# Output product of the second model's layers in three passes of high and low parts, with the pairs of heads evicted by VectorE

## The chip, the cores and the metric

The kernel runs on one core of a Trainium2 chip. The metric is the device time of one execution in microseconds (us), as the median of repeated runs. The text names the engines TensorE (PE in the profile), VectorE (DVE), ScalarE (ACT), GpSimd (POOL) and SyncE (SP), whose queue issues nearly all the loads.

## The reference

Two small transformer models are run one behind the other. The first has one layer and is not touched here. The second has two layers, each of which mixes its 256 tokens in three ways, multiplies the mix by an output matrix, and then runs a mixture of 32 experts. Cut to what matters:

```python
def hybrid_layer(x, ...):
    proj = jnp.einsum('bsd,df->bsf', rms_norm(x, norm1_g), w_in)
    ya = mla_mixer(...)              # 8 heads of 64 columns, softmax attention
    yb = stick_breaking_mixer(...)   # 4 heads of 64 columns
    yc = pool_mixer(...)             # 256 columns
    mixed = jnp.concatenate([ya, yb, yc], axis=-1)       # 256 tokens x 1024
    x = x + jnp.einsum('bsm,md->bsd', mixed, w_out)      # the output product
    return x + hier_moe(rms_norm(x, norm2_g), ...)       # 32 experts, 100 MB of weights
```

All of it is in float32.

## The kernel before, in words

Everything is kept transposed, features on the 128 partitions and tokens in the columns. All weights are streamed from memory in chunks of 128 x 2048 floats (1 MB each), in one fixed order, by one queue on SyncE (`load(n)`, L652 on). A chunk goes to a slot of on-chip memory: six slots of a `ring`, and, for the experts' weights, 15 further places that the layer's own buffers leave free when they are done with (`G`, `w_ukv1`, `sq`, `xn`, `sm`, `mixT`, eight pieces of `arena`, one half of `sm_all`; in the last layer `hT` too). `moe_slots` gives the order of the places, `slot_open` says what has to be finished before the first load into each. Since the queue works in order, a load that waits for its place holds up all loads behind it.

A layer of the second model, as TensorE goes through it:

1. The input product. It is done in three passes: each weight is split into a high part that float32r holds exactly and the remainder (`split_layer`: a copy on ScalarE makes the high part, a subtraction on VectorE the low part), the rows likewise, and high x high, high x low and low x high are summed (`split_mm`, L1248).
2. The stick-breaking heads and the projections of the eight softmax heads (L1616 to L1654).
3. Attention over 16 units (two blocks of 128 queries times eight heads), 19 steps `j` long. In step `j` TensorE computes the scores of unit `j` (L1314), turns the probabilities of unit `j-2` (`turn`, L1325), in every second step multiplies two units by their values (`value_pair`, L1679), and, `beside` this, two or (from `j` = 13) one of the first 32 products of a 128 x 128 weight of the output matrix with 256 tokens (L1695). VectorE finds the maxima (L2084, L2090) and scales the probabilities (L2100, L2107); ScalarE takes the exponentials (L902), copies the turned probabilities (`save_T`, L923) and evicts each head's result (`save_o`, L934).
4. The other 32 products (`down`, L1260), chunks 2 and 3 of the output matrix. After each pair of output rows VectorE adds the residual (L2364) and sums squares that ScalarE makes (L1109, L2355, L2357).
5. The router, and then the experts: 8 quads with 12 chunks each, 96 chunks of 1 MB.

The output matrix has four chunks of 1 MB, `A_OUT2[l]` on. Before the change its products are plain float32 (each appears as two MATMUL records in the profile). The layer's 32 + 32 products sum in banks 0 to 3. Bank 4 and 5 hold the scores, 6 and 7 the turned probabilities and the values' results.

The order of the instructions on each engine is written out by hand. `steps(segment, (stage, lag), ...)` (L637) calls, in step `s`, each stage for unit `s - lag`, in the order in which the stages are listed.

## Time and profile before

| what | value |
|---|---|
| median of 3 runs | 1204.39 us (1203.93 to 1205.64) |
| the profiled execution's own time | 1202.97 us |
| its span, first to last instruction | 1201.2 us |
| PE busy / DVE busy / ACT busy | 1115.8 / 524.0 / 427.2 us |
| mean granted clock of TensorE | 0.963 of full speed |
| moved by DMA | 322.71 MB, mean 269 GB/s |

Busy time is that of the engine's instructions in the span. The two layers of the second model take from about 574 us to the end; layer 0's attention lies at 632 to 660 us and its experts at 683 to 884 us, layer 1's attention at 942 to 971 us and its experts at 994 us to the end. Times in the text are those of the profiled execution, counted from the start of its span.

### The profile page before, as it was taken

How to read it: one execution, taken by the hardware profiler on the slowest of the kernel's cores; microseconds unless marked ns; L12 is line 12 of the kernel's file. 1: busy time of each engine (PE TensorE's matmuls, PEld its weight loads, DVE VectorE, ACT ScalarE, POOL GpSimd, SP SyncE). 2: the span in 40 equal slices, each digit the busy share in tenths (PEclk: the TensorE clock that was granted, in tenths of full speed). 3: DMA queues.
4: the chain of work that ended last, by engine and by line, in shares of the span. 5: the costliest groups of instructions: out<-in, count | busy, mean ns of one | idle time of the engine just before them, and what ended most of it. 6: DMA issues, size and time to landing. Idle time of an engine off the chain costs nothing.

```text
span 1201.2 us, 18750 instructions
## 1 busy us (share of the span) xinstructions
PE 1115.8 (93%) x7880; PEld 858.8 (71%) x7880; DVE 524.0 (44%) x996; ACT 427.2 (36%) x764; POOL 40.7 (3%) x46
## 2 busy tenths in 40 slices
PE   7999999999999999999999979978789998997776
PEld 6999999988578999999987735533369775442221
DVE  5665545785653665654775401100047542010001
ACT  5443344543453444343456401000044643110001
POOL 0000000030010000000300000000004000000000
PEclk9999999999999999999999989988889999999886
DMA  9844452462303555455385699999996849999995
GB/s 357 326 172 171 173 175 104 175 228 94 140 1 137 214 187 198 177 179 194 119 326 235 229 420 421 420 420 421 421 396 253 357 156 409 420 421 421 420 421 236
DMA packets 45913, 322.71 MB, mean 269 GB/s; under 512 B 5384, under 2 KB 5640, under 8 KB 7808
## 3 DMA queue, kind: packets, MB, share of 16 engines
q1 hardware_dynamic: 44304, 314.71, 66.6%
q0 software_dynamic: 688, 3.69, 0.9%
q10 hardware_dynamic: 832, 3.05, 0.7%
q8 instruction: 66, 1.08, 0.4%
q14 instruction: 23, 0.19, 0.0%
HBM read 320.36 MB, written 3.16 MB: 269 GB/s over the span
## 4 chain that ended last, share of the span: by engine, by line
PE 74%; DMA 16%; DVE 5%; ACT 2%; issue 2%; SPq 1%; ACTq 0%; DVEq 0%
PE bank L1250 13%; PE bank L1252 13%; PE bank L1251 13%; PE bank L1832 6%; DMA ring<-in_stream 5%; DMA arena<-in_stream 5%; PE bank L1260 4%; PE bank L1811 3%; PE bank L1846 3%; DMA G<-in_stream 2%; PE bank L1304 2%; DMA sq<-in_stream 2%; PE bank L1695 2%; DMA w_ukv<-in_stream 2%; PE bank L1314 2%
## 5 line engine op out<-in xcount | busy, mean ns | idle before, releaser
L1250 PE MATMUL bank<-r_hi,w_hi 128*128 128x272 f32 (+1 forms) x928 | 266.0, 287 | 0.0
L1252 PE MATMUL bank<-r_hi,w_lo 128*128 128x272 f32 (+1 forms) x928 | 265.3, 286 | 0.0
L1251 PE MATMUL bank<-r_lo,w_hi 128*128 128x272 f32 (+1 forms) x928 | 264.9, 285 | 0.0
L1974 DVE TENSOR_TENSOR w_lo<-ring,w_hi 128x2048 fp32r<-128x2048 f32 x65 | 148.9, 2292 | 127.9 <-ACT w_hi L855 127.9
L855 ACT ACTIVATE w_hi<-ring 128x2048 fp32r<-128x2048 f32 x65 | 124.5, 1917 | 207.1 <-PE bank L1252 207.1
L1250 PEld LDWEIGHTS bank<-r_hi,w_hi 128*128 128x128 f32 x928 | 175.9, 190 | 0.2
L1252 PEld LDWEIGHTS bank<-r_hi,w_lo 128*128 128x128 f32 x928 | 175.9, 190 | 0.0
L1251 PEld LDWEIGHTS bank<-r_lo,w_hi 128*128 128x128 f32 x928 | 175.5, 189 | 0.1
L2478 DVE TENSOR_TENSOR arena<-arena,bank 128x256 f32<-128x256 f32 x16 | 6.7, 422 | 236.5 <-ACT arena L1145 236.5
L1145 ACT ACTIVATE arena<-bank 128x256 f32<-128x256 f32 x16 | 6.1, 384 | 260.1 <-PE bank L1832 260.1
L1832 PE MATMUL bank<-arena 128*32 128x512 f32 x360 | 57.7, 721 | 27.4 <-DMA arena<-in_stream 16.8
L1811 PEld LDWEIGHTS bank<-rstd,arena 128*128 128x128 f32 x512 | 60.1, 196 | 13.6 <-issue 13.3
L1811 PE MATMUL bank<-rstd,arena 128*128 128x128 f32 x512 | 63.1, 283 | 0.0
L1832 PEld LDWEIGHTS bank<-arena 128*32 128x32 f32 x360 | 10.0, 118 | 65.2 <-issue 35.8
L1832 PE MATMUL bank<-ring,arena 128*32 128x512 f32 x272 | 40.8, 702 | 8.5 <-DMA ring<-in_stream 8.5
L2483 DVE COPY G<-bank 128x512 f32<-128x512 f32 x16 | 11.1, 691 | 73.0 <-PE bank L1846 73.0
L1260 PE MATMUL bank<-mixT,ring 128*128 128x256 f32 x192 | 42.2, 381 | 0.0
L1260 PEld LDWEIGHTS bank<-mixT,ring 128*128 128x128 f32 x192 | 36.2, 190 | 5.4 <-issue 0.6
L1252 PE MATMUL bank<-hg_hi,ring_r 128*128 128x256 f32 (+1 forms) x136 | 38.6, 284 | 0.0
L1695 PE MATMUL bank<-mixT,ring 128*128 128x256 f32 x128 | 36.9, 382 | 0.0
L1252 PE MATMUL bank<-h_hi,w_lo 128*128 128x272 f32 (+1 forms) x128 | 36.4, 285 | 0.0
L1250 PE MATMUL bank<-h_hi,w_hi 128*128 128x272 f32 (+1 forms) x128 | 36.4, 285 | 0.0
(378 smaller groups left out, 1946.4 us busy)
## 6 DMA issues: line engine op xcount, KB each, us to landing
ring<-in_stream SPq DMA_DIRECT2D x153, 1024.0 KB, 5.1
arena<-in_stream SPq DMA_DIRECT2D x71, 1024.0 KB, 23.1
sm<-in_stream SPq DMA_DIRECT2D x17, 1024.0 KB, 25.4
G<-in_stream SPq DMA_DIRECT2D x10, 1024.0 KB, 22.4
w_ukv<-in_stream SPq DMA_DIRECT2D x10, 1024.0 KB, 23.4
xn<-in_stream SPq DMA_DIRECT2D x10, 1024.0 KB, 24.4
sq<-in_stream SPq DMA_DIRECT2D x10, 1024.0 KB, 25.3
mixT<-in_stream SPq DMA_DIRECT2D x8, 1024.0 KB, 25.0
```

The source lines that it names most:

```text
L855: copy(w_hi[:, q % 2, :], chunk((A_FFN1, A_FFN2)[f] + q), ACT.Copy).then_inc(S("w_hi_ready"), 1)
L1250: mm(dst, w_high, x_high, start=first, stop=False)
L1251: mm(dst, w_high, x_low, start=False, stop=False)
L1252: return mm(dst, w_low, x_high, start=False, stop=last)
L1260: return mm(y_half(d), w[:, f, P * d:P * d + P], src(2 * c + f), start=c == 0 and f == 0 and d % 2 == 0, stop=c == 3 and f == 1, skip_grou ...
L1304: ins = mm(bank[u - base][:, 0:T2], w[:, k, c0:c0 + P], hg2[:, k, 0:T2], start=(k == 0), stop=(k == KT - 1))
L1314: ins = mm(score_bank(u, g, m)[0:u["nq"], 0:u["L"]], lhs, rhs, start=(j == 0), stop=(j == len(parts) - 1))
L1695: ins = mm(y_half(d), down_view(A_OUT2[l] + c)[:, f, P * d:P * d + P], mixed(2 * c + f), start=n < 8 and d % 2 == 0, stop=False, skip_grou ...
L1811: ins = mm(bank[4 + half][:, P * kk:P * kk + P], x_tm[:, t, P * k:P * k + P], slots[:, s % 2, t, :], start=(t == 0), stop=(t == 1))
L1832: ins = mm(bank[6][CAP * e:CAP * e + CAP, :], xg[:, s % 2, k, CAP * e:CAP * e + CAP], w[:, e, :], start=(k == 0), stop=(k == KT - 1))
L1846: ins = mm(bank[4 + half][CAP * e:CAP * e + CAP, :], hs[:, f, CAP * e:CAP * e + CAP], w[:, e, :], start=(f == 0), stop=(f == 1))
L1974: V.tensor_tensor(w_lo[:, q % 2, :], chunk((A_FFN1, A_FFN2)[f] + q), w_hi[:, q % 2, :].bitcast(F32), ALU.subtract).then_inc(S("w_lo_ready" ...
```

## The change

The output product of both layers is done in three passes too. `mixT` gets a view in float32r that holds the high parts, the low parts (`mix_lo`) take the place of `xn`. The high parts of chunks 0 and 2 go to `w_ukv1`, that of chunk 1 to `G`, that of chunk 3 to the ring slot that chunk 0 has left; each low part replaces the chunk in its own slot. The two heads of a pair now share one bank (7), all turned probabilities go through bank 6, and VectorE evicts a pair with a cast and a subtraction (`low_pair`) in place of ScalarE's two copies. The pair's value products stand before the second of the two products beside them. Four slots of the experts' weights (`G`, `w_ukv1`, `xn` and the ring slot of chunk 0) are freed later, and the order of the slots is another.

```diff
-            order = ([S_AR + 1, ring_slot[4], S_AR, ring_slot[5], S_G, S_UKV, S_XN, S_SQ, S_SM] + [S_AR + j for j in range(2, 7)]
-                     + ring_slot[0:4] + [S_AR + 7, S_MIX, S_ROOT])
+            order = ([S_AR + 1, ring_slot[4], S_AR, ring_slot[5], S_SQ, S_SM] + [S_AR + j for j in range(2, 7)]
+                     + [S_G, ring_slot[1], S_AR + 7, S_UKV, ring_slot[2], ring_slot[0], ring_slot[3], S_XN, S_MIX, S_ROOT])
...
-            return bank[6 + g % 2] if u["kind"] == "m" else bank[4 + g % 2]
+            return bank[6] if u["kind"] == "m" else bank[4 + g % 2]
+
+        pair_bank = bank[7]
...
+            if j == S_G:
+                return [freed[A_OUT2[l] + 1]]
+            if j == S_UKV:
+                return [freed[A_OUT2[l] + 2]]
...
+            if j in (S_XN, S_MIX):
                 return [("y_ready", 8 * (3 + l) + 8)]
...
                 # ScalarE
+                split_out(l, 0)
+                split_out(l, 1)
...
-                steps(SEG_M[l], (save_T, 2), (save_o, 4), (exps, 0), (save_pool, 0))
+                def late_out(g):
+                    if g == SEG_M[l][1] - 1:
+                        split_out(l, 2)
+
+                steps(SEG_M[l], (save_T, 2), (exps, 0), (save_pool, 0), (late_out, 1))
+                split_out(l, 3)
...
                 # TensorE
-                    pe.wait_ge(S("aT_saved"), g - 1)
+                    pe.wait_ge(S("aT_saved"), g if u["kind"] == "m" else g - 1)
...
+                def out_part(c, f, d, first=False, end=False):
+                    hi, lo = out_hi(l, c)[:, f, P * d:P * d + P], out_lo(l, c)[:, f, P * d:P * d + P]
+                    k = (2 * c + f + 4) % KT
+                    x_hi, x_lo = mixT_r[:, k, 0:T2], mix_lo[:, k, :]
+                    mm(y_half(d), hi, x_hi, start=first, stop=False, skip_group_check=True)
+                    mm(y_half(d), hi, x_lo, start=False, stop=False, skip_group_check=True)
+                    return mm(y_half(d), lo, x_hi, start=False, stop=end, skip_group_check=True)
...
-                pe.wait_ge(S("stick_saved"), SH * l + 1)
+                mix_ready(1)
...
+                    if j >= 4 and j % 2 == 0:
+                        value_pair(g - 4)
                     if count == 2:
                         beside(n + 1)
                     n += count
-                    if j >= 4 and j % 2 == 0:
-                        value_pair(g - 4)
-                down(A_OUT2[l], 2, 4, mixed, lambda k: [("o_saved", SEG_M[l][1] - 7 + 2 * (k - 4) + 1)])
+                for c in (2, 3):
+                    pe.wait_ge(S("w_lo_ready"), layer_split(l, 6 + c))
...
                 # VectorE
+            def split_out(l, c):
+                dve.wait_ge(S("w_hi_ready"), layer_split(l, 6 + c))
+                V.tensor_tensor(out_lo(l, c), down_view(A_OUT2[l] + c), out_hi(l, c).bitcast(F32), ALU.subtract
+                                ).then_inc(S("w_lo_ready"), 1)
...
-                steps(SEG_M[l], (weights, 2), (maxes, 0))
+                for h in range(SH):
+                    b = 64 * (h % 2)
+                    dve.wait_ge(S("stick_saved"), SH * l + h + 1)
+                    V.tensor_tensor(mix_lo[b:b + 64, 4 + h // 2, :], bank[4 + h][b:b + 64, 0:T2],
+                                    mixT_r[b:b + 64, 4 + h // 2, 0:T2].bitcast(F32), ALU.subtract).then_inc(S("mix_lo_ready"), 1)
...
+                def low_pair(g):
+                    if g % 2 == 0:
+                        q0, nq = BLOCKS2[units_all[g]["i"]]
+                        dve.wait_ge(S("o_ready"), g + 2)
+                        k = units_all[g]["h"] // 2
+                        link(V.tensor_copy(mixT_r[:, k, q0:q0 + nq], pair_bank[:, 256:256 + nq]))
+                        V.tensor_tensor(mix_lo[:, k, q0:q0 + nq], pair_bank[:, 256:256 + nq],
+                                        mixT_r[:, k, q0:q0 + nq].bitcast(F32), ALU.subtract).then_inc(S("mix_lo_ready"), 1)
...
+                steps(SEG_M[l], (weights, 2), (maxes, 0), (low_pool, 1), (low_pair, 5), (late_out, 3))
+                split_out(l, 3)
```

Two places in the order of the instructions, and one in the queue of the loads. On VectorE, in the middle of the attention of layer 0 (steps 5 and 6): `bank4` and `bank5` hold the scores of two units, the `ISA` rows are the maxima, `RECIPROCAL` and the scaling of `arena` are the probabilities. Before:

```order
L2084 ISA arena,mx<-bank5,cst 128x128 [waits scores_ready,probs_ready]
L2084 ISA mx 128x1
L2090 TENSOR_SCALAR nmx<-mx 128x1 [waits scores_taken]
L2100 RECIPROCAL rs<-sums 128x1 [waits aT_ready,exps_ready]
L2107 TENSOR_SCALAR arena<-arena,rs 128x128 [waits dve_chain]
```

and in the changed kernel:

```order
L2134 ISA arena,mx<-bank5,cst 128x128 [waits scores_ready,probs_ready]
L2134 ISA mx 128x1
L2140 TENSOR_SCALAR nmx<-mx 128x1 [waits scores_taken]
L2419 CAST mixT_r<-bank7 128x128 [waits o_ready]
L2420 TENSOR_TENSOR xn_r<-bank7,mixT_r 128x128 [waits dve_chain]
L2150 RECIPROCAL rs<-sums 128x1 [waits aT_ready,exps_ready]
L2157 TENSOR_SCALAR arena<-arena,rs 128x128 [waits dve_chain]
```

The eviction of a pair of heads stands between the maxima of step 5 and the probabilities of step 6, which TensorE's `turn` of step 6 waits for. On ScalarE, at the end of the attention of layer 0 (`arena<-bank6` and `arena<-bank7` are the copies of the turned probabilities of the last two units). Before:

```order
L902 ACTIVATE arena,sums<-arena,nmx 128x256 [waits max_ready]
L923 ACTIVATE arena<-bank6 128x256 [waits o_ready,aT_ready]
L934 ACTIVATE mixT<-bank6 64x128 [waits o_ready]
L923 ACTIVATE arena<-bank7 128x256 [waits o_ready,aT_ready]
L934 ACTIVATE mixT<-bank7 64x128 [waits o_ready]
```

and in the changed kernel:

```order
L921 ACTIVATE arena,sums<-arena,nmx 128x256 [waits max_ready]
L942 ACTIVATE arena<-bank6 128x256 [waits o_ready,aT_ready]
L864 ACTIVATE w_ukv1_r<-ring 128x2048 [waits down_used,slot2_loaded]
L942 ACTIVATE arena<-bank6 128x256 [waits o_ready,aT_ready]
L864 ACTIVATE ring_r<-ring 128x2048 [waits down_used,slot4_loaded]
```

The high part of chunk 2 is made between the last two of these copies, that of chunk 3 behind them. On SyncE's queue, the loads of layer 0's experts from the fifth on. Before:

```order
L662 DMA G<-in_stream 128x2048 [waits proj_ready]
L662 DMA w_ukv1<-in_stream 128x2048 [waits proj_ready]
L662 DMA xn<-in_stream 128x2048 [waits proj_ready]
L662 DMA sq<-in_stream 128x2048 [waits head_sums]
L662 DMA sm<-in_stream 128x2048 [waits proj_ready]
L662 DMA arena<-in_stream 128x2048 [waits pool_d_ready,aT_ready] x5
L662 DMA ring<-in_stream 128x2048 [waits down_used] x3
L662 DMA ring<-in_stream 128x2048 [waits y_ready]
L662 DMA arena<-in_stream 128x2048 [waits o_ready]
L662 DMA mixT<-in_stream 128x2048 [waits y_ready]
```

and in the changed kernel:

```order
L675 DMA sq<-in_stream 128x2048 [waits head_sums]
L675 DMA sm<-in_stream 128x2048 [waits proj_ready]
L675 DMA arena<-in_stream 128x2048 [waits pool_d_ready,aT_ready] x5
L675 DMA G<-in_stream 128x2048 [waits down_used]
L675 DMA ring<-in_stream 128x2048 [waits down_used]
L675 DMA arena<-in_stream 128x2048 [waits o_ready]
L675 DMA w_ukv1<-in_stream 128x2048 [waits down_used]
L675 DMA ring<-in_stream 128x2048 [waits down_used]
L675 DMA ring<-in_stream 128x2048 [waits y_ready] x2
L675 DMA xn<-in_stream 128x2048 [waits y_ready]
L675 DMA mixT<-in_stream 128x2048 [waits y_ready]
```

Three loads that waited for the input product's end now wait for the output product, and four in place of three (counting the `arena` load that stood behind one of them) can only start when all of it is done.

## Rows read from the trace of the kernel before

**Rows 1.** Window: length, busy PE, PEld, DVE, ACT, POOL, granted clock, DMA share, GB/s

```profile
691.00:780.00 89.00, 80.05 (x616) 41.42 (x612) 10.25 (x20) 11.13 (x32) 0.00 (x0) 0.94 1.01 420
```

**Rows 2.** The same windows, around the start of the experts in both layers

```profile
685.00:690.00 5.00, 5.00 (x48) 2.55 (x50) 1.29 (x3) 2.56 (x6) 0.00 (x0) 1.00 0.57 188
710.00:715.00 5.00, 1.99 (x11) 0.20 (x8) 0.00 (x0) 0.00 (x0) 0.00 (x0) 0.50 1.01 415
...
1000.00:1005.00 5.00, 5.00 (x49) 1.47 (x42) 0.00 (x0) 0.07 (x1) 0.00 (x0) 1.00 0.91 365
```

**Rows 3.** Timeline of SyncE's queue, layer 0: start, length, load

```profile
659.86 0.33 SPq L662 DMA_DIRECT2D ring<-in_stream  x1
668.04 7.23 SPq L662 DMA_DIRECT2D ring<-in_stream  x2
687.78 0.33 SPq L662 DMA_DIRECT2D arena<-in_stream  x1
```

**Rows 4.** Timeline of TensorE: the input product in three passes, the output product in float32

```profile
612.44 0.28 PE L1250 MATMUL bank<-w_ukv_r,xn_r 128*128 128x256 f32 x1
...
613.50 0.28 PE L1250 MATMUL bank<-w_ukv_r,xn_r 128*128 128x256 f32 x1
...
660.84 14.08 PE L1260 MATMUL bank<-mixT,ring 128*128 128x256 f32 x64
```

**Rows 5.** Timeline of TensorE, attention of layer 0, steps 5, 6 and the start of 7

```profile
639.12 0.49 PE L1314 MATMUL bank<-arena 128*128 128x128 f32 x2
...
640.43 0.38 PE L1314 MATMUL bank<-arena 128*128 128x128 f32 x2
...
641.72 0.44 PE L1679 MATMUL bank<-arena 128*64 128x128 f32 x4
642.09 0.49 PE L1314 MATMUL bank<-arena 128*128 128x128 f32 x2
```

**Rows 6.** Timeline of VectorE in step 6

```profile
640.96 0.29 DVE L2084 CUSTOM_DVE_ANT_0 arena<-bank,cst 128x128 f32<-128x128 f32 x1 [0.30 <-PE bank L1314]
...
641.37 0.16 DVE L2100 RECIPROCAL rs<-sums 128x1 f32<-128x1 f32 x1
641.57 0.29 DVE L2107 TENSOR_SCALAR arena<-arena,rs 128x128 f32<-128x128 f32 x1
```

**Rows 7.** Timeline of TensorE in the second block of queries, steps 12 to 15

```profile
650.37 0.59 PE L1314 MATMUL bank<-arena 128*128 128x256 f32 x2
...
651.98 0.66 PE L1679 MATMUL bank<-arena 128*64 128x128 f32 x8
652.57 0.70 PE L1314 MATMUL bank<-arena 128*128 128x256 f32 x2
...
655.52 0.70 PE L1314 MATMUL bank<-arena 128*128 128x256 f32 x2
```

**Rows 8.** Timeline of VectorE in step 12

```profile
651.11 0.42 DVE L2084 CUSTOM_DVE_ANT_0 arena<-bank,cst 128x256 f32<-128x256 f32 x1 [0.42 <-PE bank L1314]
...
651.66 0.16 DVE L2100 RECIPROCAL rs<-sums 128x1 f32<-128x1 f32 x1
651.86 0.35 DVE L2107 TENSOR_SCALAR arena<-arena,rs 128x256 f32<-128x256 f32 x1
```

**Rows 9.** Splits of chunks: the page's group of ScalarE's copies, VectorE's subtractions of line 1961

```profile
L855 ACT ACTIVATE w_hi<-ring 128x2048 fp32r<-128x2048 f32 x65 | 124.5, 1917 | 207.1 <-PE bank L1252 207.1
...
L1961 DVE TENSOR_TENSOR ring_r<-ring,in_hi x4: 2280/2288/2498, 585.6 to 907.5; 128x2048 fp32r<-128x2048 f32 x4
```

**Rows 10.** Timeline of ScalarE and VectorE at the start of layer 0's attention

```profile
631.32 1.59 ACT L1095 ACTIVATE mixT<-bank 64x256 f32<-64x256 f32 x4 [0.20 <-PE bank L1654]
...
632.44 0.29 DVE L2084 CUSTOM_DVE_ANT_0 arena<-bank,cst 128x128 f32<-128x128 f32 x1 [1.07 <-PE bank L1314]
```

**Rows 11.** Timeline of VectorE: residual rows behind the output product

```profile
669.86 0.76 DVE L2364 SCALAR_TENSOR_TENSOR hT<-bank,hT 128x256 f32<-128x256 f32 x2 [11.00 <-PE bank L1260]
...
673.42 0.76 DVE L2364 SCALAR_TENSOR_TENSOR hT<-bank,hT 128x256 f32<-128x256 f32 x2
```

More of the change, by code:

```diff
@@ L161, in build @@
         rstd = sb("rstd", [P, 2, T1])
-        mixT = sb("mixT", [P, KT, T1])
+        mixT, mixT_r = both("mixT", [P, KT, T1])
         G, G_r = both("G", [P, 8, GX])
@@ L383, in layer_split @@
         def layer_split(l, p):
[L384 removed]
+            return SPLIT_AT[1] + 3 * FC + 8 * l + p - 2 + 1
         def layer_hi(p):
             return (in_hi[0], w_ukv1_r[:, :])[p % 2].rearrange("p (k n) -> p k n", k=KT)
+        mix_lo = xn_r[:, :, :].rearrange("p a b -> p (a b)")[:, 0:CH].rearrange("p (k n) -> p k n", k=KT)
+        MIXED = SH + 2 + MH
         FFN_ROOT = [1, 5]
@@ L577, in build @@
                     turn, around = 0, slot_of[A_IN2[l]:A_IN2[l] + NS]
+                    last[slot_of[A_OUT2[l]]] = freed[A_OUT2[l] + 3]
                 order = moe_slots(l, around)
@@ L1094, in _ @@
                     act.wait_ge(S("stick_o_ready"), SH * l + h + 1)
-                    copy(mixT[b:b + 64, 4 + h // 2, 0:T2], bank[4 + h][b:b + 64, 0:T2], ACT.Copy
+                    copy(mixT_r[b:b + 64, 4 + h // 2, 0:T2], bank[4 + h][b:b + 64, 0:T2], ACT.Copy
                          ).then_inc(S("stick_saved"), 1)
@@ L1715, in _ @@
                     n += count
-                    if j >= 4 and j % 2 == 0:
-                        value_pair(g - 4)
-                down(A_OUT2[l], 2, 4, mixed, lambda k: [("o_saved", SEG_M[l][1] - 7 + 2 * (k - 4) + 1)])
+                for c in (2, 3):
+                    pe.wait_ge(S("w_lo_ready"), layer_split(l, 6 + c))
+                    for f in range(2):
+                        mix_ready(SH + 2 + MH // 2 + 2 * (c - 2) + f + 1)
+                        if c == 2:
+                            for d in range(KT):
+                                ins = out_part(c, f, d)
+                    if c == 2:
+                        ins.then_inc(S("down_used"), 1)
+                for d in range(KT):
+                    out_part(3, 0, d)
+                    out_part(3, 1, d, end=True).then_inc(S("y_ready"), 1)
                 last = l == LAYERS - 1
@@ L2347, in _, with low_pool, late_out @@
                     V.tensor_copy(kcat[0:64, 4 * n + 1:4 * n + 4:2, :], src[64:128]).then_inc(S("unit_read"), 1)
-                steps(SEG_M[l], (weights, 2), (maxes, 0))
+                for h in range(SH):
[3 more added lines that the diff above has]
+                                    mixT_r[b:b + 64, 4 + h // 2, 0:T2].bitcast(F32), ALU.subtract).then_inc(S("mix_lo_ready"), 1)
+                def low_pool(g):
+                    if g == POOL_AT[l]:
+                        dve.wait_ge(S("pool_saved"), 2 * l + 2)
+                        for t in range(2):
+                            V.scalar_tensor_tensor(mix_lo[:, 6 + t, :], bank[3][:, T2 * t:T2 * t + T2], gain(G_PS + 2 * l + t),
+                                                   mixT_r[:, 6 + t, 0:T2].bitcast(F32), ALU.mult, ALU.subtract
+                                                   ).then_inc(S("mix_lo_ready"), 1)
+                def low_pair(g):
[6 more added lines that the diff above has]
+                                        mixT_r[:, k, q0:q0 + nq].bitcast(F32), ALU.subtract).then_inc(S("mix_lo_ready"), 1)
+                def late_out(g):
+                    if g == SEG_M[l][1] - 1:
+                        split_out(l, 2)
+                steps(SEG_M[l], (weights, 2), (maxes, 0), (low_pool, 1), (low_pair, 5), (late_out, 3))
+                split_out(l, 3)
                 def add_squares(d):
```

42 lines of the change are left out of this document (24 added, 18 removed).

## The prediction

> **What bounds the kernel now.** I read the chain of work first, then windows, then the timelines of the two attention stages. The chain belongs to TensorE up to the output product and to DMA in the experts. In the experts' stage DMA moves 420 GB/s without a pause [rows 1], so that a chunk of 1.05 MB takes 2.5 us, and TensorE often waits for it. The end of the experts is therefore set by the moment at which that stream starts without a further gap, and this is where a shift in the output product has to arrive to count. In layer 0 the window from 685 to 690 shows 188 GB/s [rows 2]: (420 - 188) / 420 x 5 = 2.8 us idle. All 21 places were full; the next load could only be issued when the experts' first chunk was used, at 687.78 [rows 3]. Four loads had been issued at the end of the output product (675.3, the end of the merged row in [rows 3]); they take 10 us, and with a start about 1 us after issue they end near 686.4. So the gap ended near 689.3, 1.5 us after the issue. In layer 1 there is one place more, and the gap is (420 - 365) / 420 x 5 = 0.7 us, around 1000.5 [rows 2].
>
> In the attention stage TensorE stands without a gap: scores, turn, products, values follow each other, 2.97 us for two steps (639.12 to 642.09, [rows 5]), 2.95 in the late ones with one product per step (652.57 to 655.52, [rows 7]). VectorE and ScalarE have slack there, but they stand in a loop with TensorE.
>
> **The change, part by part.** *The products.* Nine matmuls of the input product's three passes start within 1.06 us (612.44 to 613.50), 0.118 each, so three passes take 0.354. The 32 float32 products of the second half take 14.08 us, 0.440 each [rows 4]. That is 0.086 less for each of 64 products, 5.5 us a layer, if TensorE set the pace throughout.
> By the Trainium skill, page "FP8 and Floating Point Precision", section on TensorE precision, true FP32 is four passes through the array; three of four would take 0.33 and save 7.0 a layer. The rows give 5.5, and the sum goes by them.
>
> *The splits of chunks 0 and 1* (1.92 us on ScalarE, 2.29 on VectorE each, [rows 9]) stand in pauses of both engines before the queries' projections are ready. I cost them at 0.2; without that cover it would be 2 x 2.29.
>
> *The start of the attention.* TensorE now waits before the first scores for the first low part of the stick-breaking heads, which needs ScalarE's copy (from 631.32, 0.4 for each of four) and a subtraction of about 0.42 (a 128 x 256 operation from a bank takes that much on VectorE, [rows 8]): 0.4 later. VectorE does four of these, 1.7 us, ahead of its first maxima, which stood at 632.44 [rows 10], so these come about 1 us later. The seventh product then waits for the pool's low parts, two subtractions that VectorE can only do after ScalarE's copies and the maxima of step 2: about 0.8 us of stall. Seven cheaper products give 0.6 back. By step 5 I count +0.8 (bounds 0 and +1.5).
>
> *The loop.* `low_pair` stands on VectorE behind the maxima of an odd step and ahead of the probabilities which the next step's turn needs. From the start of an odd step's scores: 0.53 until the maxima start (640.43 to 640.96), 0.41 to the next operation (to 641.37), then the pair's cast and subtraction, 0.60 (two operations of 128 columns of 0.29, as at 641.57, with a handshake of 0.04; bounds 0.5 and 0.7), then 0.20 + 0.29 for the probabilities [rows 5, 6] and 0.06 to TensorE: the turn starts at 2.09. TensorE itself would be there at 1.5. After it come turn 0.11, values 0.37 + 0.09, product 0.35: the two steps take 3.01, against 2.97. In the second block: 0.74 (650.37 to 651.11) + 0.55 + 0.60 + 0.20 + 0.35 + 0.07 = 2.51 to the turn [rows 7, 8], then turn 0.22, values 0.37 to 0.59 (651.98 to 652.57), 0.09, product 0.35: 3.5 to 3.8, about what it was. In the pairs with one product a step there is no second product behind: 2.51 + 0.22 + 0.68 = 3.41 against 2.95. From step 5 to 15 that sums to +0.5. So the 2.8 us that 32 products save beside the attention are lost in the loop: the scores of step 15 start at 655.52 + 0.8 + 0.5 = 656.8.
>
> *The end of the attention.* From there: turn of unit 14 at +2.51, values of units 12 and 13 to +3.4, ScalarE's copy for unit 14 until about +3.9. Now ScalarE splits chunk 2 (1.92), to +5.8, and VectorE subtracts (2.29), to +8.15. The last unit's copy and values wait behind ScalarE's split as well, but are done at about +6.9. TensorE starts chunk 2 at 656.8 + 8.2 = 665.0, against 660.84 [rows 4]: +4.1. Chunk 3's parts come 3 us later, and 5.7 us of products cover them.
>
> *The second half.* 32 products in 11.33 in place of 14.08: the output product ends +1.4. Behind it VectorE's chain of residual and squares already took 3.56 for two pairs of rows (669.86 to 673.42, [rows 11]), 1.78 a pair, about TensorE's old pace (1.76) and more than its new 1.42. Of chunk 3's gain only 0.3 is passed on, so router and experts start at 4.1 - 1.4 - 0.3 = +2.4.
>
> *The loads.* The queue issues the same 96 chunks. `G`, a ring slot and others are opened when chunk 1 has been used, in a time in which DMA stood still before; in return four chunks instead of three, and with the router's place five instead of four, move after the output product's end. Layer 0: by DMA the stream is at 1.4 + 2.5 - 2.8 = +1.1; by TensorE the first chunk is used +2.4; the later decides: +2.4. Layer 1: no such pause hid the extra chunk: 1.4 + 2.5 - 0.7 = +3.2, against +2.4 by TensorE: +3.2, taken as 3.0 since part of the earlier gap was a slow start. Sum: +2.4 + 3.0 = +5.4. The profiled execution has 1202.97 and would become 1208.4; the median of the runs shown is 1.4 above it, so I forecast 1204.4 + 5.4 = 1209.8.
>
> **The rivals.** A measurement of this kernel tells 0.2%, 2.4 us, from no change.
>
> *A, the loop is no brake.* If maxima, eviction and probabilities fit under TensorE's work (it needs only that the pair's 0.60 overlaps the 0.3 for which VectorE waits for the scores, and that the probabilities are made early), the attention gains 2.8, and the late splits cost less than they seem. Then the output product ends 5.5 - 0.8 = 4.7 earlier, experts start 3.6 earlier, both layers gain about 3.5: 1197.4. Against it: the order on VectorE is fixed, and the 2.09 is a sum of measured rows. Chance 0.08. It decides above about 2.5 us of gain by the end of the attention.
>
> *B, only the late splits cost.* The loop keeps half of its gain, TensorE waits for chunk 2 about 3 us less long than I say: chunk 2 starts +1.5, the output product ends -1.3, layer 0 is at -0.2, layer 1 at -1.3 + 2.5 - 0.7 = +0.5: 1204.7. For it: my +4.1 is a sum of ten small rows, each with some 0.1 of play. Chance 0.16.
>
> *C, the clock falls.* Before chunk 2 TensorE stands for some 3 us with only the last values between. In layer 0's experts the granted clock was 0.50 of full, 1.2 in place of 2.4 GHz, from 710 to 715 [rows 2], after TensorE had stood still for 3.7 us (the chain shows "issue" from 705.8 to 709.5). If it falls here, part of 11.3 us of products runs at half pace: 1.7 us (3.4 us at half clock, the shortest such stretch in the trace) to 5 us a layer, both layers: 1213 to 1219.
> The Trainium skill, page "TensorE: Matmul & The Clock Gate", section "Why this matters for your kernels", warns against pauses between bursts of matmuls since they cost the high clock; by that rule C is the case, and the trace agrees for its own pause.
> Chance 0.16, since the values of the last pair break the pause.
>
> *D, the worse end of each bound* without a fall of the clock (eviction 0.7, start +1.5, more at the end): +2 us a layer, 1213.5. Chance 0.1.
>
> My forecast has the remaining 0.5, by itself 1207 to 1212.
>
> **How the numbers follow.** Faster by over 2.4 us (below 1202.0): A and a little of B, 0.10. Within: most of B and the low edge of the forecast, 0.18. Slower: 0.72. The range leaves out A and the upper half of C: 1202.5 to 1214.5.
>
> **What would show it.** The product groups at 0.118 a matmul; steps 5 to 7 of layer 0 at 3.0 us with TensorE idle some 0.5 us before each even step's turn, released by VectorE's scaling; the start of the second half near 665, released by VectorE's subtraction of chunk 2; in the windows no gap of DMA between the output product's end and the experts, and one longer stand in the stretch before. The prediction is wrong if the pair of steps takes 2.7 us, if chunk 2 starts before 663, or if the stream of the experts starts later than the above although TensorE is early: then it was the order of the places.

## The result and the profile after

The changed kernel takes 1211.36 us (median of 8 executions, 1208.26 to 1216.3), the kernel before 1203.93 beside it (8 executions, 1202.1 to 1205.64). The ratio is 1.0067, with an interval of 1.0050 to 1.0084: 6 to 10 us slower, 8.1 in the middle. The forecast was +5.4 us and 1209.8, in a range of 1202.5 to 1214.5. The time lies in the range, and the whole interval lies above the 5.4. The profiled execution has 1210.42, its span (first to last instruction) is 1208.6.

First the loop. The timeline of TensorE in the changed kernel, the scores of steps 5, 6 and 7 and what stands ahead of the next turn (line 1340 is the scores, 1351 the turn, 1709 the values, 1719 to 1721 the three passes); it answers to [rows 5]:

```profile
640.09 0.39 PE L1340 MATMUL bank<-arena 128*128 128x128 f32 x2
...
641.14 0.39 PE L1340 MATMUL bank<-arena 128*128 128x128 f32 x2
641.28 0.36 PE L1719 MATMUL bank<-mixT_r,w_ukv_r 128*128 128x256 f32 x1
641.48 0.28 PE L1720 MATMUL bank<-xn_r,w_ukv_r 128*128 128x256 f32 x1
641.60 0.28 PE L1721 MATMUL bank<-mixT_r,ring_r 128*128 128x256 f32 x1
642.09 0.33 PE L1351 MATMUL bank<-cst,arena 128*128 128x128 f32 x1 [0.21 <-DVE arena L2157]
642.34 0.44 PE L1709 MATMUL bank<-arena 128*64 128x128 f32 x4
...
643.18 0.38 PE L1340 MATMUL bank<-arena 128*128 128x128 f32 x2
```

The passes start 0.12 apart, but two steps last 3.09 us in place of 2.97: the turn waits 0.21 for VectorE's probabilities and starts 2.00 after step 5's scores. VectorE in the same stretch, to be held against [rows 6]:

```profile
640.63 0.29 DVE L2134 CUSTOM_DVE_ANT_0 arena<-bank,cst 128x128 f32<-128x128 f32 x1 [0.71 <-PE bank L1340]
...
641.03 0.28 DVE L2419 CAST mixT_r<-bank 128x128 fp32r<-128x128 f32 x1
641.35 0.29 DVE L2420 TENSOR_TENSOR xn_r<-bank,mixT_r 128x128 fp32r<-128x128 f32 x1
641.55 0.15 DVE L2150 RECIPROCAL rs<-sums 128x1 f32<-128x1 f32 x1
641.74 0.29 DVE L2157 TENSOR_SCALAR arena<-arena,rs 128x128 f32<-128x128 f32 x1
```

VectorE had stood idle for 0.71 ahead of the maxima of step 5; then the cast and the subtraction of the pair take 0.52 up to the reciprocal, just where the next turn waits. This place is what the experiment pair_first moves.

The end of the attention, ScalarE and VectorE, then TensorE (lines 864 and 2011 are the two halves of a chunk's split; [rows 4, 9] of before):

```profile
660.65 0.39 ACT L942 ACTIVATE arena<-bank 128x256 f32<-128x256 f32 x1 [1.44 <-PE bank L1709]
660.93 1.90 ACT L864 ACTIVATE w_ukv_r<-ring 128x2048 fp32r<-128x2048 f32 x1
662.73 0.38 ACT L942 ACTIVATE arena<-bank 128x256 f32<-128x256 f32 x1
...
662.86 2.29 DVE L2011 TENSOR_TENSOR ring_r<-ring,w_ukv_r 128x2048 fp32r<-128x2048 f32 x1 [1.55 <-ACT w_ukv_r L864]
...
657.02 0.70 PE L1340 MATMUL bank<-arena 128*128 128x256 f32 x2
...
663.16 0.66 PE L1709 MATMUL bank<-arena 128*64 128x128 f32 x8 [1.22 <-ACT arena L942]
665.21 0.39 PE L1719 MATMUL bank<-mixT_r,w_ukv_r 128*128 128x256 f32 x1 [1.39 <-DVE ring_r L2011]
...
667.03 0.42 PE L1720 MATMUL bank<-xn_r,w_ukv_r 128*128 128x256 f32 x1
667.25 0.41 PE L1721 MATMUL bank<-mixT_r,ring_r 128*128 128x256 f32 x1
...
678.05 0.28 PE L1721 MATMUL bank<-mixT_r,ring_r 128*128 128x256 f32 x1
```

Chunk 2's products start at 665.21 instead of 660.84. Read then the two passes at 667: they lie 0.22 apart and not 0.12. The windows say why (length, busy PE, PEld, DVE, ACT, POOL, granted clock, DMA share, GB/s; [rows 2] of before for the window from 685):

```profile
661.00:665.00 4.00, 1.54 (x14) 1.01 (x13) 2.43 (x2) 3.98 (x5) 0.00 (x0) 1.00 0.47 156
665.00:669.00 4.00, 3.79 (x20) 3.79 (x21) 2.85 (x4) 1.41 (x2) 0.00 (x0) 0.60 1.01 426
669.00:673.00 4.00, 4.00 (x35) 4.00 (x35) 0.00 (x0) 0.00 (x0) 0.00 (x0) 0.97 0.49 207
...
685.00:690.00 5.00, 4.60 (x39) 4.48 (x40) 3.64 (x19) 3.48 (x9) 0.00 (x0) 1.00 1.01 426
690.00:695.00 5.00, 5.00 (x49) 2.08 (x52) 0.69 (x1) 1.83 (x3) 0.00 (x0) 1.00 0.96 357
...
981.00:985.00 4.00, 3.45 (x29) 3.46 (x30) 3.18 (x4) 1.73 (x3) 0.00 (x0) 1.00 1.01 426
```

In layer 0 the granted clock (0.60 in the mean from 665 to 669) goes to its half level, 1.2 GHz, soon after TensorE had been busy for only 1.54 of 4 us; in layer 1 the same wait is there (chunk 2 at 981.55, released by the same subtraction after 1.39 idle) and the clock stays up. The window from 685 moves 426 GB/s where it was 188: the pause of DMA is gone, as forecast, and about (420 - 357) / 420 x 5 = 0.8 us of it stand behind 690.

Next, where the 7.4 us between the two profiled spans lie. I cut each span at four rows of TensorE: P, the first 128 x 256 product of an arena tile with cst (the stick heads' running sums; 616.68 before, 617.13 after, the last point that the change cannot move in layer 0), and E, the first product of the experts' first chunk (the first 128 x 512 product, 686.65 before), in both layers.

| profiled execution | P0 | P0 to E0 | E0 to P1 | P1 to E1 | E1 to the end | timed ratio (interval) |
|---|---|---|---|---|---|---|
| before | 616.7 | 69.97 | 240.2 | 70.96 | 203.4 | 1 |
| after | 617.1 | 73.80 | 242.1 | 73.22 | 202.4 | 1.0067 (1.0050-1.0084) |
| slots_only | 617.1 | 69.99 | 240.3 | 70.95 | 203.4 | 1.0022 (1.0006-1.0038) |
| half_f32 | 618.9 | 69.77 | 241.7 | 70.46 | 203.1 | 1.0012 (0.9995-1.0028) |
| half_f32_slots | 616.7 | 69.73 | 240.0 | 70.49 | 201.2 | 1.0001 (0.9985-1.0017) |
| early_split | 618.6 | 69.70 | 240.7 | 70.69 | 203.5 | 1.0024 (1.0005-1.0042) |
| two_beside | 618.9 | 73.36 | 239.8 | 74.50 | 203.7 | 1.0054 (1.0034-1.0074) |
| no_late_split | 618.7 | 69.72 | 240.3 | 71.05 | 203.5 | 1.0023 (1.0004-1.0042) |
| passes_only | 616.8 | 66.33 | 240.6 | 67.48 | 201.6 | 0.9952 (0.9938-0.9966) |
| warm | 618.9 | 72.28 | 240.0 | 73.28 | 201.9 | 1.0049 (1.0033-1.0066) |
| pair_first | 618.6 | 70.98 | 242.4 | 72.09 | 202.2 | 1.0039 (1.0025-1.0054) |
| best_half | 619.0 | 68.91 | 239.8 | 69.66 | 201.7 | 0.9994 (0.9984-1.0003) |
| best_full | 618.5 | 68.55 | 240.9 | 69.50 | 205.4 | 1.0010 (0.9999-1.0021) |
| three_chunks | 618.7 | 68.65 | 250.5 | 69.64 | 201.5 | 1.0075 (1.0052-1.0097) |

P0 to E0 and P1 to E1 are what the change can move on TensorE; the two other pieces are the stages where DMA sets the pace. P0 itself differs by up to 2.3 us among kernels that are the same up to there, so single spans are not compared, only pieces and timed ratios. The ratio is that of the timed executions, the pieces are of one execution each.

### The profile page after: what moved, and what is told of

Same layout as the page of the kernel before. It is cut to its first block, busy times and chain, and to the rows that moved or that the text cites. A ratio compares the mean times of both kernels' runs of the same rounds, so it can differ in the third digit from the quotient of the medians.

```text
span 1208.6 us, 19042 instructions
## 1 busy us (share of the span) xinstructions
PE 1114.6 (92%) x8008; PEld 864.2 (72%) x8008; DVE 554.1 (46%) x1048; ACT 432.9 (36%) x740; POOL 40.6 (3%) x46
## 4 chain that ended last, share of the span: by engine, by line
PE 69%; DMA 19%; DVE 7%; ACT 2%; issue 2%; SPq 0%; ACTq 0%; DVEq 0%
PE bank L1276 13%; PE bank L1278 13%; PE bank L1277 13%; DMA ring<-in_stream 7%; DMA arena<-in_stream 7%; PE bank L1877 5%; PE bank L1891 3%; PE bank L1856 3%; DMA sq<-in_stream 2%; PE bank L1286 2%; PE bank L1330 2%; DMA G<-in_stream 2%; PE bank L1340 1%; PE bank L1905 1%; PE bank L1656 1%
## 5 line engine op out<-in xcount | busy, mean ns | idle before, releaser
L1856 PEld LDWEIGHTS bank<-rstd,arena 128*128 128x128 f32 x512 | 62.9, 204 | 15.9 <-issue 15.6
L1856 PE MATMUL bank<-rstd,arena 128*128 128x128 f32 x512 | 65.9, 291 | 0.0
L1877 PE MATMUL bank<-ring,arena 128*32 128x512 f32 x280 | 44.6, 738 | 19.0 <-DMA ring<-in_stream 11.2
L1877 PEld LDWEIGHTS bank<-ring,arena 128*32 128x32 f32 x280 | 8.3, 121 | 49.2 <-DMA ring<-in_stream 25.0
L1721 PE MATMUL bank<-mixT_r,ring_r 128*128 128x256 f32 x128 | 36.6, 286 | 0.0
L1277 PE MATMUL bank<-h_lo,w_hi 128*128 128x272 f32 (+1 forms) x128 | 36.4, 285 | 0.0
```

The source lines that it names most:

```text
L1277: mm(dst, w_high, x_low, start=False, stop=False)
L1721: return mm(y_half(d), lo, x_hi, start=False, stop=end, skip_group_check=True)
L1856: ins = mm(bank[4 + half][:, P * kk:P * kk + P], x_tm[:, t, P * k:P * k + P], slots[:, s % 2, t, :], start=(t == 0), stop=(t == 1))
L1877: ins = mm(bank[6][CAP * e:CAP * e + CAP, :], xg[:, s % 2, k, CAP * e:CAP * e + CAP], w[:, e, :], start=(k == 0), stop=(k == KT - 1))
```

## The experiments

Every ratio is against the kernel before on the same chip; the us behind it are the ratio's difference from 1 times the time of that kernel before. The chips differ between experiments, so two experiments are compared by their ratios. The diffs are cut to the lines that matter, and a row of dots marks a gap within one. The expectations speak of three rival explanations of the loss, L, S and C, which the first of them sets out. In the diffs, lines of the changed kernel (or of before, where it says so) are the minus lines.

**slots_only**: the kernel before with the changed order and opening of the places.

```diff
-            order = ([S_AR + 1, ring_slot[4], S_AR, ring_slot[5], S_G, S_UKV, S_XN, S_SQ, S_SM] + [S_AR + j for j in range(2, 7)]
-                     + ring_slot[0:4] + [S_AR + 7, S_MIX, S_ROOT])
+            order = ([S_AR + 1, ring_slot[4], S_AR, ring_slot[5], S_SQ, S_SM] + [S_AR + j for j in range(2, 7)]
+                     + [S_G, ring_slot[1], S_AR + 7, S_UKV, ring_slot[2], ring_slot[0], ring_slot[3], S_XN, S_MIX, S_ROOT])
```

> The kernel before, with the changed kernel's order and opening of the places for the experts' chunks, and nothing else of the change. Theory L (VectorE's serial work in the attention loop and the two late splits hold the output product back; the stream of the experts only passes that on): TensorE's times up to the output product stay within 0.3 us of the kernel before; four loads instead of three, with the router's place five instead of four, follow the output product; in layer 0 the pause of 2.8 us takes the extra 2.5 us, in layer 1 1.8 us come through: in all +1.5 to +2 us. Theory S (the order of the places is what costs): +4 us or more, with a stop of DMA beside the experts' first chunks. Theory C (the fallen clock behind TensorE's wait costs most): no change, since no wait is added.

Measured 1.0022, +2.6 us (0.7 to 4.6): a part of the loss, and not most of it. TensorE's pieces are those of before to 0.02 us. The profiled execution shows no extra piece anywhere, so where the 2.6 us arise in the timed ones this trace does not tell.

**no_late_split**: the two late splits are left out; chunks 2 and 3 are multiplied by older split numbers.

```diff
-                steps(SEG_M[l], (weights, 2), (maxes, 0), (low_pool, 1), (low_pair, 5), (late_out, 3))
-                split_out(l, 3)
+                steps(SEG_M[l], (weights, 2), (maxes, 0), (low_pool, 1), (low_pair, 5))
```

> The changed kernel without the splits of chunks 2 and 3: their products run in three passes over older split numbers, so that the result lacks these two chunks of weights. Theory L: chunk 2 starts at 661 in place of 665.2, the output product ends near 672.5, the clock does not fall; against the changed kernel -7 to -9 us, so 0 to -2 against the kernel before, held there by the places. Theory S: the loss stays above +4. Theory C: chunk 2's start matters little by itself; -2 to -4 us.

Measured 1.0023. P0 to E0 falls from 73.80 to 69.72, P1 to E1 from 73.22 to 71.05; the second half starts 45.53 after P0 in place of 48.08, and the clock stays up in both layers. The late splits cost 2.2 us in layer 1 and, with the fall of the clock, 4.1 in layer 0. The expectation missed by the amount: the second half was to start some 4.2 earlier (661 in place of 665.2) and starts 2.55 earlier, and the ratio is 5.3 us below the changed kernel's where 7 to 9 were expected. Even without the late splits it starts 1.37 later than before (44.16 after P0).

**early_split**: the same work done, but chunk 2's split cut in four and put inside the loop (VectorE's part shown).

```diff
+                def early_out(g):
+                    q = (g - SEG_M[l][0] - 9) // 2
+                    if g % 2 == 1 and 0 <= q < 4:
+                        dve.wait_ge(S("w_hi_ready"), layer_split(l, 8 + q))
+                        V.tensor_tensor(quarter(out_lo(l, 2), q), quarter(down_view(A_OUT2[l] + 2), q),
+                                        quarter(out_hi(l, 2), q).bitcast(F32), ALU.subtract).then_inc(S("w_lo_ready"), 1)
```

> The changed kernel with chunk 2's split cut in four pieces of 512 columns, on ScalarE behind the exponentials of steps 9, 11, 13 and 15 and on VectorE at the end of steps 10, 12, 14 and 16, where both wait for TensorE; chunk 3's split stays behind the attention. Theory L: chunk 2's products start at 661 to 662 of the span instead of 665.2, the output product ends near 673, the clock does not fall, and the sum is -2.5 to +0.5 us against the kernel before, 7 or more less than the changed kernel. Theory S: the loss stays above +4, since the places open in the same order. Theory C: about 2 us less than the changed kernel in layer 0 and nothing in layer 1.

Measured 1.0024, +2.9 us, the same as no_late_split: 5.2 less than the changed kernel by the ratios, where 7 or more were expected, and 2.4 above the top of the range of -2.5 to +0.5. TensorE's pieces (69.70, 70.69) agree with those without the split at all (69.72, 71.05). From the scores of step 5 to those of step 15 it takes 16.92, as in the changed kernel (16.93): the pieces cost the loop nothing. The rows of the end, TensorE: no wait at chunk 2.

```profile
663.50 0.66 PE L1716 MATMUL bank<-arena 128*64 128x128 f32 x8
664.09 0.39 PE L1726 MATMUL bank<-mixT_r,w_ukv_r 128*128 128x256 f32 x1
664.31 0.28 PE L1727 MATMUL bank<-xn_r,w_ukv_r 128*128 128x256 f32 x1
```

**two_beside**: the third pass is left out of the 32 products beside the attention, so that the low part of these weights is missing.

```diff
+                    if two:
+                        return ins
                     return mm(y_half(d), lo, x_hi, start=False, stop=end, skip_group_check=True)
```

> The changed kernel with the third pass (low part of the weights by high part of the rows) left out of the 32 products beside the attention: 32 passes of 0.118, 3.8 us of TensorE's time a layer, are left out and the result lacks them. Theory L: the loop is bound by VectorE, so chunk 2 starts within 0.5 us of the changed kernel's 665.2, and the whole is within 1.5 us of it (+5 to +7 against the kernel before). If TensorE sets the pace in the loop: up to 3.8 us less a layer, 7 in all. Theory C: no change.

Measured 1.0054, +6.5 us. A third of TensorE's product work in the loop is gone, 3.8 us a layer, and steps 5 to 15 take 16.47 in place of 16.93. The wait ahead of the turn has grown from 0.21 to 0.56 instead:

```profile
642.07 0.38 PE L1340 MATMUL bank<-arena 128*128 128x128 f32 x2
642.21 0.36 PE L1719 MATMUL bank<-mixT_r,w_ukv_r 128*128 128x256 f32 x1
642.41 0.28 PE L1720 MATMUL bank<-xn_r,w_ukv_r 128*128 128x256 f32 x1
643.25 0.33 PE L1351 MATMUL bank<-cst,arena 128*128 128x128 f32 x1 [0.56 <-DVE arena L2159]
```

TensorE alone does not set the pace of this loop. It has a share, though: the start is 0.57 shorter too, and chunk 2 starts 47.04 after P0 in place of 48.08, 1.0 earlier, twice the 0.5 expected. The timed ratio hides this, because here the clock fell in both layers (windows of 4 us):

```profile
661.00:665.00 4.00, 2.46 (x20) 1.51 (x16) 2.02 (x3) 3.65 (x4) 0.00 (x0) 0.85 0.27 88
665.00:669.00 4.00, 3.09 (x14) 3.09 (x15) 3.55 (x4) 2.09 (x3) 0.00 (x0) 0.50 1.01 426
...
979.00:983.00 4.00, 3.43 (x16) 3.43 (x17) 3.21 (x4) 1.75 (x3) 0.00 (x0) 0.50 1.00 422
```

From chunk 2 to the first expert it takes 26.3 and 27.0 us in the two layers. Where the clock stays up it takes 24.2 in layer 0 (warm, below) and 24.7 in layer 1 (the changed kernel). So the falls cost some 2.1 and 2.3 us here, more than the missing passes gave back.

**pair_first**: on VectorE the pair's work goes ahead of the maxima of an odd step.

```diff
-                steps(SEG_M[l], (weights, 2), (maxes, 0), (low_pool, 1), (low_pair, 5), (late_out, 3))
+                steps(SEG_M[l], (weights, 2), (low_pair, 5), (maxes, 0), (low_pool, 1), (late_out, 3))
```

> The changed kernel with one thing moved: on VectorE the cast and subtraction of a pair of heads stand ahead of the maxima of an odd step, where VectorE otherwise waits some 0.75 us for the scores, and no longer between these maxima and the probabilities. Theory L (order on VectorE sets the loop): the pair's 0.60 leaves the path of the turn; from the scores of step 5 to those of step 15 the time falls from 16.93 to 15.4 us, chunk 2 starts 1.5 us earlier after the input product's end, the late splits stay: -3 us against the changed kernel. If the amount of VectorE's work and not its place sets the loop: no change.

Measured 1.0039, +4.7 us, 3.4 less than the changed kernel in the middle (the two intervals overlap by 0.0004), with nothing but an order changed. Steps 5 to 15 take 14.93 in place of 16.93, where 15.4 was expected, and chunk 2 starts 45.47 after P0 in place of 48.08. VectorE:

```profile
641.40 0.29 DVE L2419 CAST mixT_r<-bank 128x128 fp32r<-128x128 f32 x1
641.73 0.29 DVE L2420 TENSOR_TENSOR xn_r<-bank,mixT_r 128x128 fp32r<-128x128 f32 x1
641.97 0.29 DVE L2134 CUSTOM_DVE_ANT_0 arena<-bank,cst 128x128 f32<-128x128 f32 x1
```

The pair's work fills what was the wait for the scores, the maxima follow without a pause. So it was the place of the 0.5 to 0.6 us and not their amount. The clock fell in both layers here, after the same two waits of 1.22 and 1.39 us as in the changed kernel, so of the 2.6 us up to chunk 2 some 1.3 a layer are lost again behind it (25.5 and 26.0 from chunk 2 to the first expert, against 24.2 and 24.7).

**warm**: eleven matmuls that nobody reads, in the two waits ahead of chunk 2.

```diff
+                def keep_warm(times):
+                    for _ in range(times):
+                        mm(bank[5][:, 0:P], ident, ident, start=True, stop=True)
```

> The changed kernel with eleven more matmuls (128 x 128 float32 of the identity, about 0.22 us each, into a bank that nobody reads) in the two waits before chunk 2: five before the last values, six behind them. Theory C: the clock does not fall after 665.8 in layer 0, the output product of 11.4 us runs in full pace, and the whole is 2 us (a fall in one layer) to 4 us (both) below the changed kernel. Theory L: chunk 2 still starts at 665.2 and the loss against the kernel before stays at +5 or more.

Measured 1.0049, +5.9 us. Chunk 2 starts 48.09 after P0, the changed kernel's 48.08, so the filler delayed nothing, and the granted clock is 1.00 in both layers (the missing pauses and the clock are what it changes):

```profile
665.00:669.00 4.00, 4.00 (x37) 3.78 (x38) 3.96 (x4) 3.13 (x3) 0.00 (x0) 1.00 0.95 377
669.00:673.00 4.00, 4.00 (x36) 4.00 (x36) 0.62 (x1) 0.00 (x0) 0.00 (x0) 1.00 0.93 393
...
981.00:985.00 4.00, 4.00 (x36) 4.00 (x35) 1.41 (x1) 0.00 (x0) 0.00 (x0) 1.00 0.95 389
```

P0 to E0 is 72.28 in place of 73.80, and P1 to E1, where the changed kernel's clock stayed up, is 73.28 in place of 73.22: the fall costs 1.5 us in a layer. The 2.2 us between the two timed ratios are of that order, though their intervals overlap. By the Trainium skill, "TensorE: Matmul & The Clock Gate", section "Why this matters for your kernels", pauses between bursts of matmuls cost the clock. Layer 0 agrees: with the waits of 1.22 and 1.39 us it falls to 0.60, with them filled it stays at 1.00. Layer 1, with the same waits and the clock up, shows that they need not cost it.

**passes_only**: the kernel before, new places, three passes over numbers that need no split (the rounded rows in place of the weights): no splits and no low parts.

```diff
+                def three(c, f, d, start, stop):
+                    w = xn_r[:, d, 0:P]
+                    for i in range(3):
+                        ins = mm(y_half(d), w, mixed(2 * c + f), start=start and i == 0, stop=stop and i == 2, skip_group_check=True)
+                    return ins
```

> The kernel before with the new places and with three passes for every one of the 64 output products, over numbers that need no splitting (the rounded rows stand in for the weights and one part for both, so the output product's result is not the layer's): no splits, no low parts, no pair bank. It is the saving of TensorE alone. Theory L and the prediction's rival A: both halves of the output product run at TensorE's pace, 5.5 us less a layer, of which 1 is lost to VectorE's chain behind it and 1.8 to the places in layer 1: 1196 to 1198, -6 to -8. Theory S: the places hold it at the kernel before's time or above.

Measured 0.9952, 5.8 us (4.1 to 7.4) less than before, a little under the 6 to 8 expected, which its interval reaches. TensorE's pieces fall by 3.64 and 3.48. That is what three passes are worth here, with the new places, if the parts cost nothing.

**half_f32** and **half_f32_slots**: chunks 2 and 3 stay float32, and in the second one the places open early.

```diff
+                    if c >= 2:
+                        return mm(y_half(d), down_view(A_OUT2[l] + c)[:, f, P * d:P * d + P], mixT[:, k, 0:T2],
+                                  start=False, stop=end, skip_group_check=True)
```

> The changed kernel with chunks 2 and 3 left as float32 products of unsplit numbers (no late splits; of a pair of heads one plain copy on VectorE in place of a cast and a subtraction); chunks 0 and 1 keep their three passes, and the places their new order. Theory L: start +0.8, pairs of steps at 2.7 to 2.8 us in place of 3.09, the late ones 3.1, the second half starts within 0.7 us of the kernel before (660.8 of the span) and takes 14.1; with the places' +1.8 the sum is +1 to +2.5 us against the kernel before, so about 5 us less than the changed kernel. Theory S: still +5 or more. Theory C: the clock stays up in the second half, and about 2 to 4 us of the 7 are gone.

> As half_f32, and the places open as early as this form allows: the second input's place and the first ring place after chunk 0, G, the next ring place and xn after chunk 1, so that only three loads follow the output product, as before the change. Theory L: -1 to +0.5 us against the kernel before, 1.5 to 2 less than half_f32. Theory S: 4 or more less than half_f32. Theory C: the same as half_f32.

Measured 1.0012 and 1.0001, +1.4 and +0.1 us. Their TensorE pieces are the same (69.77 and 70.46, 69.73 and 70.49), a little under those of before. The order of the places is worth 1.3 us between them (1.5 to 2 expected), less than its uncertainty.

**best_half** and **best_full**: half_f32_slots and early_split with the order of pair_first and a shorter start.

```diff
-                    if n in (6, 16):
+                    if c == 0:
+                        f, d = ([(0, d) for d in range(6)] + [(1, d) for d in range(6)] + [(0, 6), (0, 7), (1, 6), (1, 7)])[n]
...
+                    if n in (12, 16):
                         mix_ready(SH + 2)
```

> half_f32_slots with the pair's copy ahead of the odd maxima and a shorter start: two of the four low parts of the stick heads behind the first maxima, and the columns of bank 3 last among chunk 0's products, so that the pool's low part is awaited by the 13th product instead of the 7th. Theory L: 1.3 us less up to chunk 2 (the pool's stall of 0.43, 0.3 to 0.5 of the scores' start, 0.3 to 0.5 of the loop), -2.5 us in all against half_f32_slots and the kernel before: 1200 where the kernel before has 1202.5.

> early_split (all three passes, chunk 2 split in four pieces inside the loop) with the pair's work ahead of the odd maxima and the shorter start of best_half. Theory L: loop -1.0 to -1.5, start -0.8 a layer, so 4 us less than early_split, which stood 2.9 above the kernel before: -1 to -2 against the kernel before. The pieces now compete for the same waits on VectorE, so the loop's gain may be half of that: 0.

Measured 0.9994 (0.9984 to 1.0003) and 1.0010 (0.9999 to 1.0021). Both are clearly faster than the changed kernel, neither is told from the kernel before. Both expectations missed: best_half was to gain 2.5 us on half_f32_slots and the ratios differ by 0.8, best_full was to lie 0 to 2 below the kernel before and lies 1.2 above it in the middle. TensorE reaches the experts 1.1 to 1.5 us earlier in each layer, as expected, but the timed ratios hold at most a part of it. For best_half the pieces of its profiled execution add to 580.0 us against 584.5 before, which the timed ones do not repeat; why is open. In best_full the two other pieces grow by 0.7 and 2.0 us. Its windows of DMA behind the attention are full or nearly so from 665 to 689 (383 to 428 GB/s):

```profile
665.00:669.00 4.00, 4.00 (x36) 4.00 (x36) 1.31 (x1) 0.49 (x2) 0.00 (x0) 1.00 1.01 428
669.00:673.00 4.00, 4.00 (x37) 4.00 (x35) 2.07 (x6) 1.31 (x4) 0.00 (x0) 1.00 0.96 387
...
681.00:685.00 4.00, 3.50 (x29) 3.38 (x30) 2.77 (x19) 2.60 (x5) 0.00 (x0) 1.00 1.01 426
685.00:689.00 4.00, 4.00 (x39) 2.53 (x42) 1.66 (x4) 2.81 (x6) 0.00 (x0) 1.00 0.99 414
```

Ten loads, from the one that opens at chunk 1's last product on, stand in one line, and no pause is left to hide one. That this is what took the gain is argued here, not shown.

**three_chunks**: best_full with chunk 3 in float32 and the first ring place opened at chunk 0's end.

```diff
-                     + [S_G, ring_slot[1], S_AR + 7, S_UKV, ring_slot[2], ring_slot[0], ring_slot[3], S_XN, S_MIX, S_ROOT])
+                     + [ring_slot[0], S_G, ring_slot[1], S_AR + 7, S_UKV, S_XN, ring_slot[2], ring_slot[3], S_MIX, S_ROOT])
```

> best_full with chunk 3 left in float32: chunks 0 to 2 in three passes (chunk 2 split in four pieces in the loop), chunk 3 unsplit, so that its heads need one copy, the first ring place opens at chunk 0's last product (about 645) and xn at chunk 2's; three loads instead of four follow the output product. In the trace of best_full TensorE reached the experts 1.4 us earlier than before in each layer, and the time was 1.2 above the kernel before. If the late opening of the places took that gain (the loads are then in a line from chunk 1's last product on): TensorE reaches the experts at the same time as in best_full within 0.3 us, and the whole falls by 2.5 us or more, to 1 to 2 us below the kernel before. If the places do not matter there: the same time as best_full, +1.

Measured 1.0075, 9 us above before: the expectation failed, and not by TensorE's pieces, which are those of best_full to 0.14. The loss is in E0 to P1, 250.5 us, 9.6 more than in best_full. TensorE's waits from 640 on (waited for: us, times, longest):

```profile
PE bank L1337 <- DMA ring<-in_stream: 7.4, 1, 7.4
```

And its timeline at layer 1's start:

```profile
892.52 9.92 PE L1337 MATMUL bank<-arena,ring 128*128 128x256 f32 x32 [7.38 <-DMA ring<-in_stream]
```

Layer 0's experts have 96 chunks for 21 places that are used in turn; the last, number 95 from 0, goes to place 95 mod 21 = 11 of the order. In the new order that is the first ring place, the place of layer 1's first input chunk. Its load can't be issued before the experts' last product. In the orders of before and of the change the ring's places hold chunks 87 and earlier. My expectation had counted when places open and not what stands in them at the end; whether the places took best_full's gain is therefore still open.

## Why the prediction was right

- **The products**: 0.118 a pass, as read from [rows 4]; in layer 1, where the clock stays up, the last matmul of the second half starts 11.31 us after the first (981.55 to 992.86), with its own 0.12 that is 11.43, and 11.33 was forecast.
- **The start**: +0.8 forecast, +0.52 measured (step 5's scores 22.96 after P0, before 22.44). The pool's stall is 0.43 and not 0.8.
- **The loop**: two steps 3.01 forecast, 3.09 measured; the turn at 2.09, measured 2.00, with TensorE idle for 0.21 ahead of it where the prediction named some 0.5; the late pairs 3.41, measured 3.35 (653.67 to 657.02); in all +0.5 forecast, 16.93 against 16.40 = +0.53 measured. two_beside and pair_first show the mechanism. Rival A (the loop is no brake, 1197.4) failed by it; passes_only, which has no parts to make and no pairs to evict on VectorE, measures 5.8 us less than before, where rival A had 7.
- **The end of the attention**: 8.2 us from step 15's scores to chunk 2 forecast, 8.19 measured; before 5.32. Chunk 2 starts +4.4 later in the span, +3.9 after P0; +4.1 forecast. no_late_split agrees: without the splits chunk 2 starts 2.55 earlier, and what is left of the 3.9 is 1.37, start and loop (0.52 and 0.53) for the most part. Rival B (chunk 2 at +1.5) failed.
- **Behind the product**: +1.0 from VectorE's chain forecast; from the end of the output product's last row to the first expert 11.73 before and 12.60 after, and 12.24 and 13.10 in layer 1: +0.9 in both.
- **P to E**: +2.4 in both layers forecast. Layer 1 has +2.26, layer 0 +3.83, of which 1.5 are the clock. So rival C happened, in one layer of the profiled execution. I had it as an alternative; it is an addition, present in some layers and kernels (one execution of each kernel was profiled), and at 1.5 us a layer it is a little below the 1.7 to 5 that rival C gave it.
- **The loads**: 0.6 us more in layer 1, the least certain term. slots_only measures 2.6 for both layers, with an interval from 0.7 up. early_split and no_late_split, the latter on another chip, also have TensorE's pieces at those of before within 0.3 and the new places, and measure +2.9 and +2.8, so about 2.7 with the new places and TensorE as before is what three kernels show. The term was mis-sized, probably; the cause is argued and not shown: I counted four loads against three behind the product's end and not that everything from chunk 1's end on stands in one line. In the profiled execution 1.9 us more lie between E0 and P1, in which ScalarE waits for layer 1's third input chunk:

```profile
897.01 1.91 ACT L858 ACTIVATE in_hi<-ring 128x2048 fp32r<-128x2048 f32 x1 [1.87 <-DMA ring<-in_stream]
```

Of the kernels with the same places half_f32 has this wait too (1.84), and warm and two_beside have none. In pair_first it is absent as well, and yet the same copy starts 206.3 us after E0, as late as here (206.1; before 204.1). So it comes and goes and is not all of the 1.9; why it comes is open, and no step of mine had it. Against it E1 to the end is 1.0 shorter. The pieces add to 0.4 + 3.8 + 1.9 + 2.3 - 1.0 = 7.4, the difference of the spans. The forecast's 5.4 are too small by 2.7 against the timed 8.1. Two terms can make that up, the clock (left out of the sum, 2.2 between the ratios of the changed kernel and warm) and the places (0.6 in the sum, some 2.7 measured); their intervals are too wide to say how much is whose. That the time fell inside the range owes something to luck: the range leaves out the upper half of rival C, and the clock fell in only one layer of the profiled execution, where two_beside and pair_first lost it in both.

## What to carry to other kernels

Passes saved on TensorE are worth little in a loop that another engine closes (1.0 us of 3.8 up to chunk 2 in two_beside): add up that engine's operations between the two points where TensorE waits for it, and look whether new work can be done while that engine waits anyway, instead of behind its wait; here one swapped pair of stages gave 2 us of 17. A large preparation behind a loop is better cut up and put into the loop's idle slots, where it cost the loop nothing that the trace shows (16.92 against 16.93). And a change of buffers must be followed to the end of the stage: which place the last chunk lands in (the remainder of the number of chunks divided by the number of places) decided some 9 us.

## What the runs showed of the hardware that was not expected

- The same wait ahead of chunk 2 (1.22 and 1.39 idle with the last values between) brought the clock to half in layer 0 and not in layer 1 of one execution; in pair_first, with the same waits, and in two_beside (1.33, then 0.93 and 1.21) in both. With no wait or with filler (early_split, best_full, warm) it fell in neither. Passes then start 0.21 to 0.22 apart in place of 0.12.
- P0 lies at 616.7 to 617.1 in five of the profiled executions and at 618.5 to 619.0 in the nine others, although nothing ahead of it differs. Which place the clock falls at in the stage ahead differs too: in the changed kernel at 352 to 356 us (0.60), in early_split at 308 to 316 (0.57 and 0.58). What goes with P0 in all fourteen is how long the clock stands at half in that stage: about 3 us in the five early ones (before at 351 to 355, 0.54 and 0.66 in the windows 351 to 354 and 354 to 355), about 7 us or more in the nine late ones; no run tests that this is the cause. A single span therefore carries some 2 us that have nothing to do with the edit.
